# One plan table for a hybrid attention and state-space layer on eight cores, and its weight array laid out partition first

## The edit

One table, PLAN, now lists for each unit of WORK the unit and the small steps behind it, in place of the rules OWN_BEHIND, PE_DELAY and STEPS. In it the window units stand at places 0, 9, 13 and 21 (u) and 30, 39, 47 and 65 (kv), the key unit at 51 and `y` at 54. LOAD is WORK with each window and key unit moved ahead by LOAD_AHEAD places. Window and key units may also use the early slot and the last_ring slots. The four magnitude tiles of the powers get a tile each, and their turns are made in the powers' own tile; the attention's small steps all stand behind the glu unit. In DRAM the weight array goes from [unit][partition][2048] to [partition][unit][2048]; the 8 KB of a partition and unit stay together, and neighbouring partitions' rows of a unit are 97 units apart. The first unit gets a small array of its own as well.

```diff
-BANKED = [s for s, *_ in STREAMS]
...
-OWN_BEHIND = (4, 7, 3, 10, 5, 12, 11, 7)
-PE_DELAY = (0, 1, 2, 3, 7, 3, 1, 3)
-SPLIT_AHEAD = (6, 5, 5, 4, 7, 3, 4, 2, 7)
-ROWS_AHEAD = (5, 3, 3, 7)
-STEPS = {"first": ("first", 0, (0, 0, 0, 2, 3),
-             ("own_sum", "heads", "angles", "tables", "params")),
-         "q": ("q", 1, (2, 2),
-             ("q_out", "q_turn")),
-         "qidx": ("qidx", 1, (0, 2),
-             ("qidx_out", "qidx_turn")),
-         "powers": ("first", 0, (8, 9, 13, 13, 19, 19, 21, 24, 24),
-             ("vd0", "vm0 vd1", "vs0", "vm1 vd2", "vs1", "vm2 vd3", "vs2", "vm3", "vs3")),
-         "ssm": ("u", 0, (0, 4, 9, 10, 11, 11, 12, 13, 13, 17, 19, 19, 20, 25, 26, 26, 29),
-             ("sums", "u_out", "V0 V1", "V2 V3", "V4 V5", "V6 V7", "b_make", "c_make", "b_turn0 b_turn1", "state", "u_turn", "wave", "bu0 bu1",
-              "bu2 bu3", "z0", "z1", "y")),
-         "keys": ("key", 0, (1, 2, 4, 4, 4, 4, 4, 5, 8, 8, 8, 8, 8, 9, 11, 11),
-             ("keys_raw", "key_turn", "kidx_turn", "logit0 logit1", "logit2 logit3", "logit4 logit5", "logit6 logit7", "fold", "topk0",
-              "topk1", "topk2", "topk3", "topk4", "topk5", "topk6", "topk7 bias")),
-         "attention": ("kv", 0, (0, 5, 6, 7, 7, 7, 8),
-             ("kv_out", "k_turn0 k_turn1", "score0 score1 score2 score3", "turn0 turn1", "turn2 turn3 pv0 pv1", "pv2 pv3", "a_turn"))}
+PLAN = (
+    "u params rates", "qidx", "qidx angles", "qidx", "qidx", "qidx own_sum", "qidx vd0 tables vm0 heads", "qidx", "qidx", "u qidx_out",
+    "q vs0 qidx_turn", "q", "q vd1", "u", "q vm1 vd2 vs1", "q", "q q_out", "q", "q vm2", "ag sums vs2", "ag vd3", "u u_out vm3", "ag", "ag", "ag",
+    "ag", "ag", "ag vs3 V0 V1", "sg V2 q_turn", "sg", "kv V3 V4 ag_out", "sg b_make", "sg V5", "m0 c_make V6", "m0 sg_out",
+    "m0 V7 b_turn0 b_turn1 state", "m0", "m0 u_turn", "m0 sg_turn", "kv wave bu0", "m0", "m0 bu1", "m1 bu2", "m1", "m1", "m1 bu3 m0_out", "m1 z0",
+    "kv m1_out keys_raw", "m1", "m1 z1", "m1", "key", "m2 key_turn", "m2", "m2 kidx_turn y logit0 logit1", "m2 logit2 logit3 logit4 logit5",
+    "m2 logit6 logit7", "m2 fold", "m2", "m2 topk0 topk1", "m3 topk2 topk3", "m3 m2_out topk4", "m3", "m3", "m3 topk5", "kv topk6 kv_out", "m3", "m3",
+    "m3 topk7 bias k_turn0 k_turn1", "glu m3_out score0 score1 turn0 score2 score3 turn1 pv0 turn2 pv1 turn3 pv2 pv3 glu_out a_turn", "so0", "so0",
+    "so1", "so1", "ao0 so0_out", "ao0 so1_out ao0_out", "ao0", "ao0", "ao1", "ao1", "ao1 m_turn0", "ao1 ao1_out", "wo0 m_turn1", "wo0", "wo0", "wo0",
+    "wo0 gain wo0_out", "wo0", "wo0 wo1_out", "wo0", "wo1", "wo1", "wo1", "wo1", "wo2 end_part", "wo2 wo2_out", "wo2", "wo2 end")
+LOAD_AHEAD = (0, 8, 2, 7, 6, 7, 3, 1, 0)
+SPLIT_AHEAD = (6, 7, 3, 8, 9, 6, 5, 4, 5)
+ROWS_AHEAD = (5, 2, 4, 8)
+SPARE = 0
...
+    count, work, after = {}, [], []
+    for line in PLAN:
+        stream, *jobs = line.split()
+        count[stream] = count.get(stream, -1) + 1
+        work.append((stream, count[stream]))
+        after.append(jobs)
+    load = list(work)
+    for unit, ahead in zip(WINDOW + [("key", 0)], LOAD_AHEAD):
+        at = load.index(unit)
+        load.remove(unit)
+        load.insert(max(at - ahead, 0), unit)
+    return load, work, after
+
+
+LOAD, WORK, AFTER = orders()
+BANKED = [s for s, i in WORK if i == 0 and s not in ("u", "kv")]
...
     for unit in LOAD:
         if WORK_AT[unit] >= U_OUT:
             free[RING] = max(free[RING], Y_AT + 1)
-        n = free.index(min(free[:RING] if unit in SPLITS else free))
+        n = min((i for i in range(len(free)) if unit not in SPLITS or not RING < i <= RING + LATE_SLOTS),
+                key=lambda i: free[i] - (SPARE if i >= RING and unit != LOAD[0] else 0))
...
-    w_units = np.empty((len(in_units), P, UNIT), np.float32)
+    w_units = np.empty((P, len(in_units), UNIT), np.float32)
+    w_first = np.empty((P, UNIT), np.float32)
     for n, (stream, i) in enumerate(in_units):
         w = whole[stream]
         k = UNIT // w.shape[2]
-        w_units[n] = w[:, k * i:k * i + k, :].reshape(P, UNIT)
+        w_units[:, n, :] = w[:, k * i:k * i + k, :].reshape(P, UNIT)
         if (stream, i) == SPLITS[0]:
-            w_units[n] = w_units[n].reshape(P, UNIT // 512, 512).transpose(1, 0, 2).reshape(P, UNIT)
+            w_first = np.ascontiguousarray(w_units[:, n, :].reshape(P, UNIT // 512, 512).transpose(1, 0, 2).reshape(P, UNIT))
     steps = np.repeat(given["log_dt"][0].reshape(PAIRS, 2), STATE, axis=1)
...
-        ang_t, ang_kt, mag_c, turn_f, turn_a = (at(n, kv_at + 2 * KB * i, [512]) for i, n in enumerate(
-            ("ang_t", "ang_kt", "mag_c", "turn_f", "turn_a")))
+        ang_t, ang_kt, ang_s = (at(n, kv_at + 2 * KB * i, [512]) for i, n in enumerate(("ang_t", "ang_kt", "ang_s")))
+        mags = [at(f"mag_{c}", kv_at + KB * place, [512]) for c, place in enumerate((0, 2, 4, 10))]
...
+        early_lo = at("early_lo", u_tok_at, [UNIT], F32R)
+        last_lo = at("last_lo", powers_at, [LAST_SLOTS, UNIT], F32R)
...
+        def low_at(n):
+
+            if n < RING:
+                return ring_lo[:, n, :]
+            return early_lo[:, :] if n == RING else last_lo[:, n - RING - 1 - LATE_SLOTS, :]
...
-                sp.dma_start(ring[:, slot_of(SPLITS[0]), here], w_units[OWN_FIRST, P // 4 * k:P // 4 * k + P // 4, :].rearrange("r (s n) -> (r s) n", n=512)
+                sp.dma_start(ring[:, slot_of(SPLITS[0]), here], w_first[P // 4 * k:P // 4 * k + P // 4, :].rearrange("r (s n) -> (r s) n", n=512)
...
-                    sp.dma_start(slot_at(SLOT[n]), w_units[in_units]).then_inc(unit_loaded[SLOT[n]], 16)
+                    sp.dma_start(slot_at(SLOT[n]), w_units[:, in_units, :]).then_inc(unit_loaded[SLOT[n]], 16)
...
-                        mm(into, x_hi[:, row, tok], ring_lo[:, slot, here], start=False, stop=False)
+                        mm(into, x_hi[:, row, tok], low_at(slot)[:, here], start=False, stop=False)
...
-                high, w = w_hi[:, 0:n], ring[:, slot_of(unit), 0:n]
+                high, w = w_hi[:, 0:n], slot_at(slot_of(unit))[:, 0:n]
...
-                        if c:
-                            act.wait_ge(powers_ready, c)
-                        go(mag_c[:, :], scratch_of(job + "_z")[:, :], ACT.Exp).then_inc(read_of(job + "_z"), 1)
+                        if c == 0:
+                            act.wait_ge(tables_ready, 1)
+                        go(mags[c][:, :], scratch_of(job + "_z")[:, :], ACT.Exp).then_inc(read_of(job + "_z"), 1)
...
-
+                        act.wait_ge(x_ready, 1)
...
-                high, low, w = w_hi[:, 0:n], ring_lo[:, slot, 0:n], ring[:, slot, 0:n]
+                high, low, w = w_hi[:, 0:n], low_at(slot)[:, 0:n], slot_at(slot)[:, 0:n]
...
+                    elif job == "rates":
...
-                        turns = scratch_of(job + "_t")
+                        c, turns = int(job[2:]), scratch_of(job + "_t")
+                        turn_f, turn_a = (powers[:, r, 4 * c:4 * c + 4, :].rearrange("p j n -> p (j n)") for r in (1, 0))
...
-                            last = v.tensor_tensor(part, part, mag_c[:, :], ALU.mult)
+                            last = v.tensor_tensor(part, part, mags[c][:, :], ALU.mult)
```

More of the change, by code:

```diff
@@ L117, in last_of, with step_of @@
     return max(i for (s, _), i in WORK_AT.items() if s == stream)
-def step_of(chain, job):
-    stream, _, offsets, jobs = STEPS[chain]
-    return (0 if stream == "first" else last_of(stream)) + offsets[jobs.index(job)]
+def step_of(job):
+    return next(i for i, jobs in enumerate(AFTER) if job in jobs)
 U_OUT = last_of("u")
-Y_AT = step_of("ssm", "y")
+Y_AT = step_of("y")
 def slots():
@@ L151 @@
 SLOT, BEHIND, TURN = slots()
[L154 to L179, removed]
 SCRATCH = ("own_sum", "sums", "key_turn", "kidx_turn", "heads", "qidx_turn", *(f"logit{j}" for j in range(8)), "fold", "q_turn", "u_turn",
@@ L262, in laid_out @@
             "w_units": w_units,
+            "w_first": w_first,
             "params": np.ascontiguousarray(np.concatenate(params, axis=1)),
@@ L287, in own_layout, with hybrid_kernel @@
             "key_bias": keys.reshape(1, SEQ)}
-def hybrid_kernel(nc, w_key, w_units, b_merge, g_final, ssm_b, ssm_c, x_rest_in, x_first_in, key_bias_in,
+def hybrid_kernel(nc, w_key, w_units, w_first, b_merge, g_final, ssm_b, ssm_c, x_rest_in, x_first_in, key_bias_in,
                   consts_in, out):
@@ L559, in _ @@
                 elif stream == "key":
-                    sp.dma_start(ring[:, SLOT[n], 0:KD * IDX_DIM], w_key).then_inc(unit_loaded[SLOT[n]], 16)
+                    sp.dma_start(slot_at(SLOT[n])[:, 0:KD * IDX_DIM], w_key).then_inc(unit_loaded[SLOT[n]], 16)
                 elif n == len(LOAD) - 1:
                     half = UNIT // 2
-                    sp.dma_start(slot_at(SLOT[n])[:, 0:half], w_units[in_units, :, 0:half]).then_inc(unit_loaded[SLOT[n]], 16)
```

(28 more changed lines are left out.)

## What the kernel has to compute

```python
def hybrid_layer(x, ...):
    h = rms_norm(x, g_norm)
    proj = h @ w_in                                 # 2048 -> 8784 columns
    q, k, v, att_gate, q_idx, k_idx, w_idx, u, ssm_gate, merge = split(proj)
    ... # q, k, q_idx, k_idx get a partial rotary turn
    att = dsa_attention(q, k, v, q_idx, k_idx, w_idx)
    y_a = (att * silu(att_gate)) @ w_att_out
    s = gelu(s5_ssm(u, ...))
    s = s * sigmoid(s @ w_glu + b_glu)
    y_b = (s * silu(ssm_gate)) @ w_ssm_out
    gates = sigmoid(merge + b_merge)
    mixed = gates[0] * y_a + gates[1] * y_b
    return x + mixed @ w_out                        # then the final rms_norm

# dsa_attention: score of each key = sum over 16 index heads of relu(q_idx . k_idx) * w_idx,
#   keys up to the query's chunk of 64; the 128 best keys; softmax attention, 8 heads, 2 key heads
# s5_ssm: x[t] = lambda * x[t-1] + B u[t] (32 groups x 64 complex states), y = Re(C x) + D u
```

## Baseline

| what | value |
|---|---|
| time, median of 3 runs | 345.96 us (345.35 to 346.76) |
| profiled execution, slowest core | span 350.3 us (cores 341.4 to 350.3 us) |
| TensorE (PE) busy | 311.9 us, 89% |
| VectorE (DVE) busy | 180.0 us, 51% |
| ScalarE (ACT) busy | 113.3 us, 32% |
| DMA packets | 17876, 108.23 MB, mean 309 GB/s |
| weight queue q1 | 107.16 MB, 92.5% of the 16 engines' span |
| chain that ended last | PE 52%, DMA 32%, DVE 8%, issue 2% |

### Profiler output for the unedited kernel

One profiled execution on the slowest core, in us unless ns is written; L12 is line 12 of the kernel. 1 busy time (PEld: TensorE's weight loads), 2 busy tenths in 40 slices (PEclk: granted clock), 3 DMA queues, 4 the chain that ended last, 5 costly groups with the idle time before them and its releaser, 6 DMA issues.

```text
span 350.3 us, 4323 instructions; the slowest of 8 cores (341.4 to 350.3 us)
## 1 busy us (share of the span) xinstructions
PE 311.9 (89%) x1714; PEld 171.2 (49%) x1714; DVE 180.0 (51%) x381; ACT 113.3 (32%) x181; POOL 9.2 (3%) x22
## 2 busy tenths in 40 slices
PE   0897899799999699999998879899997989999774
PEld 0682473274773277766435545332663663343442
DVE  3822878878803443089848950456998421310001
ACT  3721922868236814210610220540030730000021
POOL 0020000000000100001010000000000200000000
PEclk9999899999999989999999989959999999999998
DMA  7999999999999999895999866999989999999992
GB/s 204 320 324 332 329 342 324 322 332 327 341 319 307 322 328 342 286 309 190 309 316 346 287 230 250 325 298 342 302 318 301 327 340 334 344 338 341 345 369 97
DMA packets 17876, 108.23 MB, mean 309 GB/s; under 512 B 2368, under 2 KB 4032, under 8 KB 5696
## 3 DMA queue, kind: packets, MB, share of 16 engines
q1 hardware_dynamic: 17040, 107.16, 92.5%
q0 software_dynamic: 672, 0.58, 0.6%
q10 hardware_dynamic: 144, 0.21, 0.2%
HBM read 107.42 MB, written 0.52 MB: 308 GB/s over the span
## 4 chain that ended last, share of the span: by engine, by line
PE 52%; DMA 32%; DVE 8%; SPq 3%; issue 2%; ACT 1%; ACTq 0%
DMA ring<-in_w_units 24%; PE bank L654 23%; DMA early_slot<-in_w_units 8%; PE window L682 5%; PE window L684 5%; PE window L683 5%; DVE score_in L1212 3%; DVE top L1211 3%; PE scratch L766 3%; PE scratch L617 1%; PE bank L696 1%; SPq L566 1%; PE window L798 1%; PE window L811 1%; PE bank L711 1%
## 5 line engine op out<-in xcount | busy, mean ns | idle before, releaser
L654 PE MATMUL bank<-ring,x_own_fm 128*64 128x512 f32 (+1 forms) x464 | 104.2, 593 | 11.0 <-DMA ring<-in_w_units 11.0
L654 PEld LDWEIGHTS bank<-ring,x_own_fm 128*64 128x64 f32 x464 | 32.4, 142 | 69.8 <-issue 55.3
L682 PE MATMUL window<-w_hi,x_hi 128*128 128x512 f32 x128 | 51.9, 405 | 10.1 <-DVE x_lo L1182 10.1
L683 PE MATMUL window<-ring_lo,x_hi 128*128 128x512 f32 x128 | 51.0, 399 | 0.0
L684 PE MATMUL window<-w_hi,x_lo 128*128 128x512 f32 x128 | 50.9, 397 | 0.0
L682 PEld LDWEIGHTS window<-w_hi,x_hi 128*128 128x128 f32 x128 | 24.8, 194 | 20.0 <-issue 13.3
L1130 DVE TENSOR_TENSOR ring_lo<-ring,w_hi 128x2048 fp32r<-128x2048 f32 x7 | 16.0, 2291 | 34.2 <-ACT w_hi L894 34.2
L684 PEld LDWEIGHTS window<-w_hi,x_lo 128*128 128x128 f32 x128 | 24.7, 193 | 5.4
L683 PEld LDWEIGHTS window<-ring_lo,x_hi 128*128 128x128 f32 x128 | 24.8, 194 | 5.0
L894 ACT ACTIVATE w_hi<-ring 128x2048 fp32r<-128x2048 f32 (+1 forms) x8 | 14.4, 1803 | 29.0 <-DMA ring<-in_w_units 15.1
L1520 DVE TENSOR_TENSOR res<-bank,g_row 128x256 f32<-128x256 f32 (+1 forms) x3 | 1.5, 513 | 30.5 <-ACT squares_out L1099 30.5
(11 more groups left out here) (308 smaller groups left out, 392.0 us busy)
## 6 DMA issues: line engine op xcount, KB each, us to landing
ring<-in_w_units SPq DMA_DIRECT2D x75, 1024.0 KB, 16.8
late_ring<-in_w_units SPq DMA_DIRECT2D x8, 1024.0 KB, 18.5
early_slot<-in_w_units SPq DMA_DIRECT2D x6, 1024.0 KB, 20.4
last_ring<-in_w_units SPq DMA_DIRECT2D x6, 1024.0 KB, 12.5
x_raw<-in_x_rest SPq DMA_DIRECT2D x6, 448.0 KB, 20.3
ring<-in_w_units SPq DMA_DIRECT2D x4, 256.0 KB, 8.1
last_ring<-in_w_units SPq DMA_DIRECT2D x2, 512.0 KB, 28.7
x_raw_first<-in_x_rest SPq DMA_DIRECT2D x2, 448.0 KB, 7.9
```

Of the source, the lines that this page charges most:

```text
L654: last = mm(bank[OWN * half:OWN * half + OWN, 0:width], stationary(stream, row), w[:, k, width * half:width * half + width], start=row == ...
L682: mm(into, x_hi[:, row, tok], w_hi[:, here], start=row == 0, stop=False)
L683: mm(into, x_hi[:, row, tok], ring_lo[:, slot, here], start=False, stop=False)
```

## On the chip

The edit saved 1.3% of the run time.

The changed kernel takes 341.8 us at the median of four runs against 345.75 us for the kernel before on the same chip; the ratio is 0.987 (95% interval 0.984 to 0.989). The forecast was 340.0 us, 334.0 to 347.5. In one of the changed kernel's four runs (378.5 us; the others took 340.7 to 342.1 us) and in most runs of the experiments e5 to e9, some cores were held at a mean granted clock of about 0.9 or less and ended 10 to 40 us later than the rest: medians take in all runs, ratios with an interval leave such runs out, and for e5 to e9 only runs and cores without that, called undisturbed, are read and no interval is given.

The account below looks back on a forecast made before the run. The prediction took the weight stream to bound the kernel: 3.3 + 3.2 = 6.5 us less, minus about 0.5 us for the attention steps, from 345.75 us gave 340.0 us, 8 times in 10 between 334.0 and 347.5 us.

Parts of the forecast that it names:

- the stream bounds the kernel: Whole kernel: weight stream at 320 to 345 GB/s sets the end; three stretches without free slots lose 9.7 us.
- pacing opens its holes: At window units: each puts TensorE some 8 us behind the stream and needs about six own units to catch up.
- the hole at 155 us: First stretch of lost stream time, at kv 0 and kv 1, 4 places apart: 3.3 us lost.
- the first term: At kv 0 and kv 1: moving them 9 places apart closes the first hole, 3.3 us less.
- the holes from 205 to 225 us: After TensorE's 3.28 us stop ahead of y and the key unit: two stretches losing 6.4 us together.
- a later y closes half of them: At y, five places later: the scan has time and slots free sooner; half of 6.4 us, 3.2 us less.
- the layout gives nothing: Weight array in DRAM: packets stay 8 KB, so partition-first layout brings no gain and no loss.
- The rival of a 2% slower stream: Weight rows 97 units apart read about 2% slower, over 6 us, giving 351 us; slower by over 0.5%: chance 0.16.
- The attention steps in one lump: At the attention steps, where 14 slots buffer the stream: one lump costs about 0.5 us.
- a second one: Holes at 205 to 225 us: the later y wins half of 6.4 us, 3.2 us less.

Follow-up runs that it names:

- e5: The changed kernel with all eight index score products behind unit 54; 350.11 us in one undisturbed run, 1.000 of the kernel before.
- e9: The changed kernel with kv 0, 1, 2 back at 33, 37, 48 and the kernel before's leads; 349.87 us in one undisturbed run, 0.998 of the kernel before.

## Review

### Why the prediction was right, and where its steps were not

**Main cause.** The change is faster (341.8 against 345.75 us, ratio 0.987) because the weight stream, which sets the end, waits less for free slots: from 10 to 320 us it stood idle 5.4 us per core instead of 8.7 us. Respacing kv 0, 1 and 2 does most of that: moved alone in the kernel before, they bring the idle time to 5.9 us and the time to 0.995 (0.992 to 0.998); moved back in the changed kernel, the idle time is 8.7 us again and one run took 0.998 of the kernel before's time. The other part is the new order of the small steps from unit 50 on: after the change no core loses TensorE's clock around the index scores, and a core that lost it ended some 4 us later. With the moved kv units and these steps put into the kernel before, the time was about 0.986 to 0.990 of it (an estimate from the cores of six runs). Within these steps the spread index scores weigh most as far as the runs go: with them alone on top of the moved kv units one run took 0.985, and with them put back behind one unit in the changed kernel one run took 1.000. The runs of 0.998 and 1.000 were on other chips, where the stream of these two kernels was also slower, by about 2 us from 10 to 145 us, so the size of each part isn't settled.

**That the stream bounds the kernel, and pacing opens its holes: right.** The prediction reckoned that a window unit puts TensorE some 8 us behind and that kv 0 and kv 1, 4 places apart, caused the hole at 155 us. With them 9 apart the idle time from 145 to 170 us fell from 3.9 to 0.2 us; the forecast term was 3.3 us.

**That closed holes stay closed: wrong, it was left out of the sum.** The same move opens a new hole at 170 to 200 us, 3.2 us of idle time where there was 0.5 us. It appears with the kv units moved alone too (3.3 us), so it belongs to the spacing. Net of it, the first term is worth about 1 us (3.7 - 2.7).

**That the holes from 205 to 225 us come from the stop ahead of y, and that a later y closes half of them: neither the reason nor the size was right.** With y left in its old place and only the kv units moved, the idle time from 200 to 225 us went from 3.2 us to nothing. With the kv units moved back and all else as changed, the later y among it, it was 0.9 us, so the changed steps close most of this hole too; which of them does isn't shown, and the two parts don't add up here. And the size was read off the slowest core, which lost 7 us from 200 to 225 us where the mean of eight lost 3.2 us. The forecast of 3.2 us thus met the 3.0 us of the mean by luck. Moving y itself back to unit 50 in the changed kernel made TensorE stop for 8.08 us, since the scan before it had moved later as well: y's new place is a need of the plan.

**TensorE's clock: missed altogether.** Six of eight cores before, and none after, ran from 210 to 235 us at a mean granted clock of 0.80 to 0.86, with stretches at 0.50 (1.2 GHz), in which four score matmuls took 2.56 instead of 1.61 us. In another execution of the same steps, with only the array's layout changed, two of eight did. The engine had waited 0.8 to 2.4 us for a ScalarE copy, and again for each relu; before the change it also stopped 1.9 to 3.3 us ahead of y. With the kv units moved alone, the five cores whose clock fell ended 3.6 us later on the mean than the three whose clock stayed, and the slowest core is the time: that is where most of that run's gain went. From 225 to 275 us these five moved 311 GB/s and the three 340 GB/s; the DMA share shows only about half of this (2.2 us idle against none). The timed runs of the kernel before agree: on the chip with the most of them, over 17 runs, 40 cores with a mean clock below 0.976 have a mean span of 344.7 us and 40 with 0.985 or more have 340.5 us, and in 13 of the 17 the slowest core is one of the former (56 others are left out). These are comparisons between cores; no run changed the clock alone. With the kv units moved back the clock held on all eight cores and the time was still 0.998, so the clock alone doesn't bring the gain. The changed order, with y behind the turn of the index keys and own units between the scores, showed 1.00 on all eight cores in each of three kernels that have it. This agrees with the Trainium skill, "TensorE: Matmul & The Clock Gate", Part 1, which says that a hardware monitor sets the clock to one of two levels by how busy the array has lately been. Which of the two, the hidden copy or the spread scores, keeps the clock up isn't settled: with the scores together behind y four cores stayed at 1.00, and with them spread but the copy bare three of four did, and the fourth showed 0.93. Putting them together cost in another way, 4.1 us of idle stream, as no slot is given back meanwhile.

**That the layout gives nothing: right.** With the layout put back in the changed kernel the ratio was 0.988, and with the new layout alone in the kernel before 0.999 (0.996 to 1.002). The rival of a 2% slower stream, 351 us, didn't come on this chip; on two others, kernels with the changed start of the plan and the new array did stream 2% slower in their first 60 us, and which of the two makes it wasn't tried. The Trainium skill, "DMA: Bandwidth & Descriptors", section "Latency and other measured facts", gives lower rates for row pitches at large powers of two (103 GB/s at 4 MiB) and full rate (214 GB/s) with that pitch padded by 4 KiB. The pitch here is 97 x 8 KB, no power of two, and the 0.999 agrees.

**The attention steps in one lump, 0.5 us lost: not seen.** From 250 to 275 us the stream's idle time after the change is 0.3 us (0.9 before); the slots that are free by then may hide the lump, which no run tried.

**The sum.** The forecast was 6.0 us less; 4.0 us came. The pieces were 3.3 us of idle time, net of the new hole, and the clock, worth some 4 us to a core that is spared its fall; they overlap, since a slow TensorE also starves the stream behind it. So the forecast came near with a first term some 2 us too large (the hole that the move opens), a second one whose size was luck and a clock that it had left out.

### What to carry to other kernels

Where a weight stream sets the end, list for each stretch the idle time of the stream on all cores, and put the units that hold TensorE longer than their transfer lasts far enough apart for it to catch up; then look for the hole that the move opens. Between such units, spread small steps that give back no slot, and give each engine's queue the order in which its inputs come: one split queued too early put a kernel 3.8% above the kernel before. When some cores end later than others, compare their granted clock and the bytes that their streams moved by stretch, since the slowest core counts. Here the clock fell where eight small score products, each pair paced by ScalarE, stood together, on 13 of 24 cores in three kernels, and on none of 24 where other matmuls stood between; four cores with them together behind y kept it too.

### What the runs showed of the hardware that was not expected

- The same kernel, on cores of one chip in one execution, kept or lost TensorE's clock at the same place: with the kv units moved alone, three cores at 1.00 and five at 0.73 to 0.80 from 210 to 235 us, and the length of the wait ahead of the scores doesn't part them: core 0 kept it after 1.62 us, core 2 lost it after 1.57 us.
- The streams differ by chip. From 12 to 60 us, before any hole, the kernels with the changed plan and the partition-first array moved 326 to 327 GB/s on two other chips, and kernels with the old plan's start and the unit-first array 332 to 334 GB/s on the same two. On the chip of the layout runs both layouts gave 334 GB/s in this stretch under the changed plan. Whether layout or plan makes the 2% there wasn't tried, and over a whole stream it would be several us.
